# Half-size weight staging, loads issued slot by slot, and norm squares spread over the tile

## The chip, the cores and the metric

The kernel runs on all 8 cores of one Trainium2 chip. Each core takes one of the 8 sequences of the batch and does the whole network on it; the cores exchange nothing. The metric is the device time in microseconds of the slowest core.

## What is computed

A trunk of four residual layers over 2048 positions with 1024 features; everything is float32 outside, and the kernel multiplies in bfloat16.

```python
for i in range(4):
    hn = rms_norm(h, mix_norm[i])
    if i % 2 == 0:   # layers 0, 2: gated convolution
        b, c, x = split(hn @ conv_w_in)             # 1024 -> 3 x 1024
        h = h + (b * conv3(c * x)) @ conv_w_out
    else:            # layers 1, 3: spatial gating in chunks of 128 positions
        u, v = split(hn @ sg_w_in)                  # 1024 -> 2 x 1024
        h = h + (u * (W_s @ layer_norm(v) + b)) @ sg_w_out
    hn = rms_norm(h, ffn_norm[i])
    h = h + (silu(hn @ w_gate) * (hn @ w_up)) @ w_down      # 1024 -> 2816 -> 1024
    h = h + sigmoid(rms_norm(h, ple_norm[i]) @ ple_w_gate) * (p[i] @ ple_w_proj)
return rms_norm(h, final_norm)
```

## The kernel before

Features lie on the 128 partitions in 8 chunks (`KC`), positions on the free axis in 4 tiles of 512 (`NT`, `TT`). The residual `h` (float32), its normed copy `hn` and the intermediate `act` (both bfloat16) stay in on-chip memory the whole time. Only the weights and the PLE input `pT` stream in.

**Order of the work.** The program is a list of blocks, each with its weight loads and a function that emits its instructions. Every engine runs its instructions in the order in which they were added (`Prog.add`), and a wait on a semaphore holds all that stands behind it on that engine. Dependencies are found from keys, such as `("slot", si)` for a weight slot or `("ps", b)` for a PSUM bank. The last loop of `build_program` (L708 to L727) goes through the blocks. Before it emits a block it issues loads, and after it the slots of that block are free again. So a load's DMA and its cast stand in the queues in front of the block that is emitted next. All loads of a block are issued together, when as many slots are free as it has loads.

**Loads.** `load_block` brings one weight tile of up to 128x2048 elements (1 MB of float32) by one DMA on SyncE's queue into one of two staging buffers `stg`. Then one cast to bfloat16 brings it into one of eight slots. Casts go in turn to GpSimd, ScalarE, VectorE and ScalarE (`cast_engs`, L269). The DMA waits until the cast before has emptied its staging buffer; the cast waits for the DMA and until TensorE no longer reads the slot.

**Blocks of a layer.** A conv mixer has four blocks of three loads (C, X and B weights of 256 columns; L420, copies on ScalarE L432, conv steps on VectorE and ScalarE). A gating mixer has a set-up block without slots, which loads the position matrix `wsT` through a staging buffer and masks it on GpSimd (L478, L482); TensorE's first step of the layer (L485) needs it. Then come one block of four loads (v, L512 to L555) and four of one (u, L580, multiply on VectorE L585). `proj_residual` has four loads: for each tile and each of 8 output chunks `dc`, TensorE accumulates 7 or 8 matmuls (L390) into one of two banks and VectorE adds the bank to `h` (L395). The FFN goes through three thirds of 8, 7 and 7 column groups of 128. Each third has three or four blocks of two loads (gate and up; L610, Silu L620 on ScalarE, multiply L624 on VectorE, two pairs of banks) and one `proj_residual` with the rows of `w_down`. The PLE's first block has six loads: four of its gate, `wpp`, and the first tile of `pT`. They are held to the end of the PLE. Tiles 1 to 3 are blocks with one load each (a tile of `pT`). For each of 8 chunks of a tile, TensorE makes the gate (L650) and the projection (L657), ScalarE the Sigmoid (L663), and VectorE a multiply (L666) and the add to `h` (L669).

**Norms.** A norm of a tile is 8 Squares of `h` on ScalarE (L306), 8 matmuls with a constant matrix that sum them over the features (L312, `stats`), Ln and Exp on ScalarE (L318, L321), and 8 products on VectorE (`apply`, L330) that write `hn`. `interleave` spreads the next norm over the projection or PLE that makes its input. In tile `tt`, chunk 3 is followed by the sums of tile `tt - 1`, chunks 4 to 7 by two products each, and chunk 7 by the 8 Squares of tile `tt`. After the last tile its sums and products follow at once.

Of the kernel before, what the change touches and what calls it, by code (L numbers as in the profile page):

```python
# [183 lines left out]
def build_program(T=SEQ, layers=(0, 1, 2, 3), final=True):  # L184
    TT = min(512, T)
    NT = T // TT
# [19 lines left out]
    ple_w_proj = din("ple_w_proj", [DEPTH, PLE, D])  # L206
    outT = nc.dram_tensor("outT", [D, T], F32, kind="ExternalOutput").ap()

    NSLOT = 8
    NSTG = 2  # L210
    SLOT_EL = 2048

    with ExitStack() as es:
        def sb(name, shape, dt):
            return es.enter_context(nc.sbuf_tensor(name, list(shape), dt))

        h = sb("h", [128, KC, T], F32)
        hn = sb("hn", [128, KC, T], BF16)
        act = sb("act", [128, KC, T], BF16)
        slots = [sb("slot%d" % i, [128, SLOT_EL], BF16) for i in range(NSLOT)]  # L220
        stgs = [sb("stg%d" % i, [128, SLOT_EL], F32) for i in range(NSTG)]
        smalls = sb("smalls_sb", [128, NS], F32)
        onesD = sb("onesD", [128, 128], BF16)
        ones1 = sb("ones1", [128, 128], BF16)
# [24 lines left out]
        P = Prog(nc)  # L249
        blocks = []  # L250
# [4 lines left out]
        def tl(tt):  # L255
            return slice(tt * TT, (tt + 1) * TT)
# [7 lines left out]
        for tt in range(NT):  # L264
            P.add("sp", lambda e, tt=tt: e.dma_start(out=h[:, :, tl(tt)], in_=xv[:, :, tl(tt)]),
                  writes=[("h", kc, tt) for kc in range(KC)], dma_key="x%d" % tt)

        state = {"slot": 0, "stg": 0, "cast": 0}
        cast_engs = ("pool", "act", "dve", "act")  # L269

        def load_block(src_ap, shape, si):
            a, b = shape
            n = a * b
            assert n <= SLOT_EL
            gi = state["stg"] % NSTG
            state["stg"] += 1
            ce = cast_engs[state["cast"] % len(cast_engs)]
            state["cast"] += 1
            stg_v = stgs[gi][:, 0:n].rearrange("p (a b) -> p a b", a=a)
            slot_v = slots[si][:, 0:n].rearrange("p (a b) -> p a b", a=a)  # L280
            P.add("sp", lambda e: e.dma_start(out=stg_v, in_=src_ap), writes=[("stg", gi)],
                  dma_key="stg%d" % gi)
            if ce == "act":
                P.add("act", lambda e: e.activation(out=slots[si][:, 0:n], in_=stgs[gi][:, 0:n], func=AF.Copy),  # L284
                      reads=[("stg", gi)], writes=[("slot", si)])
            else:
                P.add(ce, lambda e: e.tensor_copy(out=slots[si][:, 0:n], in_=stgs[gi][:, 0:n]),  # L287
                      reads=[("stg", gi)], writes=[("slot", si)])
            return slot_v, ("slot", si)

        def wview(w2d):
# [2 lines left out]
        cnt = {"sq": 0, "rstd": 0, "hn": 0, "tmp": 0, "g": 0}  # L294

        class Norm:

            def __init__(self, gcol0, to_out=False):
                self.gcol0 = gcol0
                self.to_out = to_out  # L300
                self.ri = {}

            def squares(self, tt):
                for kc in range(KC):
                    wr = [("sq", kc)] + (SCR_KEYS if kc == 0 else [])
                    P.add("act", lambda e, kc=kc, tt=tt: e.activation(  # L306
                        out=sq_t[kc], in_=h[:, kc, tl(tt)], func=AF.Square),
                        reads=[("h", kc, tt)], writes=wr)

            def stats(self, tt):  # L310
                for kc in range(KC):
# [45 lines left out]
        def norm_block(norm):  # L357
# [2 lines left out]
                    norm.whole_tile(tt)  # L360
            add_block([], compute)

        def interleave(after, tt, dc):
            if after is None:
                return
            if tt >= 1:
                if dc == 3:
                    after.stats(tt - 1)
                elif dc >= 4:
                    after.apply(tt - 1, [2 * (dc - 4), 2 * (dc - 4) + 1])  # L370
            if dc == KC - 1:
                after.squares(tt)
                if tt == NT - 1:
                    after.stats(tt)
                    after.apply(tt, range(KC))

        def proj_residual(w2d, nk, after=None):
            wv = wview(w2d)
# [253 lines left out]
        def ple(L, after):  # L632
# [75 lines left out]
        from collections import deque  # L708
        free = deque(range(NSLOT))
        release_at = {}  # L710
        issued = 0
        nblk = len(blocks)
        blocks[0]["views"] = []
        assert not blocks[0]["loads"]
        blocks[0]["compute"]([])
        issued = 1
        for i in range(1, nblk):
            while issued < nblk and (issued <= i or len(free) >= len(blocks[issued]["loads"])):
                b = blocks[issued]
                assert len(free) >= len(b["loads"]), "not enough weight slots"  # L720
                b["slots"] = [free.popleft() for _ in b["loads"]]
                b["views"] = [load_block(ap, shp, si) for (ap, shp), si in zip(b["loads"], b["slots"])]
                release_at.setdefault(issued + b["hold"], []).extend(b["slots"])
                issued += 1
# [60 lines left out]
```

How the kernel before makes its waits and increments, by code:

```python
        def run(engname, eh):  # L132
            known = {}
            for op in per_eng[engname]:
                need = {}
                for d in op.deps:
                    if d.dma_sem is not None:
                        key = ("d", id(d.dma_sem))
                        sem, val = d.dma_sem, d.dma_val
                    else:
                        if self._skip_same_engine(op, d):
                            continue
                        key = ("e", d.eng)
                        sem, val = esem[d.eng], d.seq
                    if known.get(key, 0) >= val:
                        continue
                    if key not in need or need[key][1] < val:
                        need[key] = (sem, val)
                for key, (sem, val) in need.items():
                    eh.wait_ge(sem, val)
                    known[key] = val
                inst = op.emit(eh)
                if op.dma_sem is not None:
                    inst.then_inc(op.dma_sem, 16)
                elif op.signal:
                    inst.then_inc(esem[engname], 1)
```

## Time and profile before

| what | value |
|---|---|
| time of three runs | 3481.83, 3561.57 and 3783.11 us; median 3561.57 us |
| the profiled execution | 3487.85 us |
| its span, slowest core | 3486.3 us (the eight: 3459.4 to 3486.3 us) |
| TensorE matmuls | 3087.7 us busy, 89% of the span, 13988 matmuls |
| VectorE | 1458.7 us busy, 42% |
| ScalarE | 976.1 us busy, 28% |
| GpSimd | 109.2 us busy, 3% |
| DMA | 248.04 MB, 71 GB/s on average |

The profiled execution has a time of its own, 1.6 us above its span; all rows below are from it. Busy time is that of the engine's own instructions; matmuls are pipelined, so one matmul's duration (384 ns on average at L610) is longer than the distance from one to the next.

### The profile page before, as it was taken

Reading aid. Unit: us, or ns where it says so; the run is one execution under the profiler, and the core shown is the slowest. Engines: PE = TensorE matmul, PEld = TensorE weight load, DVE = VectorE, ACT = ScalarE, POOL = GpSimd, SP = SyncE. Lnnn points to the kernel's source line nnn. Section 1 sums busy time; section 2 is a strip of 40 time slices with the busy share of each in tenths; the row PEclk is TensorE's granted clock in tenths of the full one; section 3 lists DMA queues with packets and bytes.
Section 4 is the critical chain, followed back from the end, with each engine's and each line's share of the span. In section 5 each row is a group of like instructions: output and inputs, shape, how many; then the busy total and the mean of one; then the engine's idle time right before and its main releaser. Section 6 shows DMA issues by size and latency. Waiting matters only on the chain.

```text
span 3486.3 us, 39993 instructions; the slowest of 8 cores (3459.4 to 3486.3 us)
## 1 busy us (share of the span) xinstructions
PE 3087.7 (89%) x13988; PEld 1362.1 (39%) x13988; DVE 1458.7 (42%) x2315; ACT 976.1 (28%) x1383; POOL 109.2 (3%) x75
## 2 busy tenths in 40 slices
PE   6999999988499999997799899999685899999976
PEld 2444444433244444443344344444232344444432
DVE  4554223255565232325655523132465552323255
ACT  4333111235323212124432321212353232121244
POOL 0000000000000000000000000000000000000000
PEclk9999999999799999999899999999897999999998
DMA  6221212211321212112122211221103212221112
GB/s 194 85 85 61 85 46 90 71 42 44 109 74 43 87 62 80 58 46 73 36 86 85 89 56 57 71 82 46 63 22 109 73 53 85 65 70 58 46 55 103
DMA packets 231123, 248.04 MB, mean 71 GB/s; under 512 B 3984, under 2 KB 213008, under 8 KB 230928
## 3 DMA queue, kind: packets, MB, share of 16 engines
q1 hardware_dynamic: 230928, 245.48, 21.9%
q8 instruction: 118, 1.93, 0.2%
q14 instruction: 77, 0.63, 0.1%
HBM read 237.07 MB, written 8.39 MB: 70 GB/s over the span
## 4 chain that ended last, share of the span: by engine, by line
PE 73%; DMA 9%; DVE 8%; ACT 6%; issue 4%; SPq 0%; ACTq 0%; DVEq 0%; POOL 0%; POOLq 0%
PE ps L610 32%; PE ps L390 22%; PE ps L420 8%; PE ps L650 4%; PE ps L580 3%; PE ps L312 2%; DMA stg<-ffn_w_down 2%; DVE hn L330 2%; ACT slot L284 2%; DVE act L555 2%; DMA stg<-sg_w_in 1%; DMA stg<-conv_w_in 1%; DMA stg<-pT 1%; DVE stats L520 1%; DMA stg<-ple_w_gate 1%
## 5 line engine op out<-in xcount | busy, mean ns | idle before, releaser
L610 PE MATMUL ps<-hn,slot 128*128 128x512 bf16 x5632 | 1242.2, 384 | 72.8 <-ACT tmpA L620 72.3
L610 PEld LDWEIGHTS ps<-hn,slot 128*128 128x128 bf16 x5632 | 554.8, 99 | 757.7 <-issue 110.9
L390 PE MATMUL ps<-act,slot 128*128 128x512 bf16 x3840 | 841.6, 379 | 10.0 <-DVE h L395 8.1
L624 DVE TENSOR_TENSOR act<-ps,tmpA 128x512 bf16<-128x512 f32 x352 | 241.8, 691 | 989.6 <-PE ps L610 878.8
L390 PEld LDWEIGHTS ps<-act,slot 128*128 128x128 bf16 x3840 | 372.0, 98 | 473.0 <-issue 33.9
L395 DVE TENSOR_TENSOR h<-ps,h 128x512 f32<-128x512 f32 x512 | 353.9, 691 | 416.6 <-PE ps L390 416.5
L620 ACT ACTIVATE tmpA<-ps 128x512 f32<-128x512 f32 x352 | 208.3, 597 | 884.8 <-PE ps L610 876.2
L284 ACT ACTIVATE slot<-stg 128x2048 bf16<-128x2048 f32 (+2 forms) x118 | 208.0, 1762 | 798.3 <-PE ps L390 358.0
L420 PE MATMUL ps<-hn,slot 128*128 128x512 bf16 x1536 | 343.0, 386 | 35.5 <-ACT tmpA L432 15.5
L650 PE MATMUL ps<-hn,slot 128*128 128x512 bf16 x1024 | 262.7, 403 | 58.3 <-ACT tmpA L663 43.1
L330 DVE SCALAR_TENSOR_TENSOR hn<-h,smalls_sb,rstd 128x512 bf16<-128x512 f32 x384 | 269.2, 754 | 46.8 <-ACT rstd L321 46.8
L306 ACT ACTIVATE zbuf<-h 128x512 bf16<-128x512 f32 x416 | 240.6, 623 | 166.5 <-DVE h L395 147.2
L420 PEld LDWEIGHTS ps<-hn,slot 128*128 128x128 bf16 x1536 | 151.6, 99 | 226.7 <-issue 53.9
L287 POOL CAST slot<-stg 128x2048 bf16<-128x2048 f32 (+2 forms) x59 | 104.1, 1764 | 3244.9 <-PE ps L610 788.9
L650 PEld LDWEIGHTS ps<-hn,slot 128*128 128x128 bf16 x1024 | 102.6, 102 | 200.8 <-issue 98.3
L312 PE MATMUL ps<-zbuf,onesD 128*128 128x512 bf16 x416 | 115.7, 400 | 43.2 <-ACT zbuf L306 40.7
L666 DVE TENSOR_TENSOR tmpB<-ps,tmpA 128x512 f32<-128x512 f32 x128 | 88.2, 689 | 132.8 <-ACT tmpA L663 118.1
L657 PE MATMUL ps<-slot 128*128 128x512 bf16 x256 | 80.6, 398 | 57.9 <-ACT slot L284 27.7
L287 DVE CAST slot<-stg 128x2048 bf16<-128x2048 f32 (+2 forms) x59 | 66.7, 1130 | 139.7 <-DMA stg<-sg_w_in 37.9
L580 PE MATMUL ps<-hn,slot 128*128 128x512 bf16 x512 | 117.0, 393 | 6.1 <-DVE act L585 6.1
L512 PE MATMUL ps<-slot,hn 128*128 128x512 bf16 x512 | 118.3, 386 | 0.0
L663 ACT ACTIVATE tmpA<-ps 128x512 f32<-128x512 f32 x128 | 73.3, 595 | 128.9 <-PE ps L650 82.7
(43 smaller groups left out, 944.7 us busy)
## 6 DMA issues: line engine op xcount, KB each, us to landing
stg<-ffn_w_gate SPq DMA_DIRECT2D x40, 1024.0 KB, 5.3
stg<-ffn_w_up SPq DMA_DIRECT2D x40, 1024.0 KB, 7.2
stg<-ffn_w_down SPq DMA_DIRECT2D x32, 896.0 KB, 5.4
stg<-conv_w_in SPq DMA_DIRECT2D x24, 1024.0 KB, 6.4
stg<-ffn_w_down SPq DMA_DIRECT2D x16, 1024.0 KB, 5.9
stg<-ple_w_gate SPq DMA_DIRECT2D x16, 1024.0 KB, 5.7
stg<-sg_w_in SPq DMA_DIRECT2D x16, 1024.0 KB, 7.0
h<-xT SPq DMA_DIRECT2D x4, 2048.0 KB, 19.9
```

Of the source, the lines that this page charges most:

```text
L284: P.add("act", lambda e: e.activation(out=slots[si][:, 0:n], in_=stgs[gi][:, 0:n], func=AF.Copy), reads=[("stg", gi)], writes=[("slot", si)])
L306: P.add("act", lambda e, kc=kc, tt=tt: e.activation(out=sq_t[kc], in_=h[:, kc, tl(tt)], func=AF.Square), reads=[("h", kc, tt)], writes=wr)
L312: P.add("pe", lambda e, kc=kc: e.matmul(ps[:, 7, 0:TT], onesD[:], sq_t[kc], start=(kc == 0), stop=(kc == KC - 1)), reads=[("sq", kc), "one ...
L330: P.add("dve", lambda e, kc=kc, tt=tt, ri=ri: e.scalar_tensor_tensor(out=hn[:, kc, tl(tt)], in0=h[:, kc, tl(tt)], scalar=smalls[:, gcol0 + ...
L390: i = e.matmul(ps[:, b, 0:TT], blk[:, j, di * 128:(di + 1) * 128], act[:, j, tl(tt)], start=(j == 0), stop=(j == nk - 1))
L395: P.add("dve", lambda e, dc=dc, tt=tt, b=b: e.tensor_tensor(out=h[:, dc, tl(tt)], in0=ps[:, b, 0:TT], in1=h[:, dc, tl(tt)], op=ALU.add), r ...
L420: i = e.matmul(ps[:, b, 0:TT], blk[:, kc, ci * 128:(ci + 1) * 128], hn[:, kc, tl(tt)], start=(kc == 0), stop=(kc == KC - 1))
L580: i = e.matmul(ps[:, b, 0:TT], blk[:, kc, ci * 128:(ci + 1) * 128], hn[:, kc, tl(tt)], start=(kc == 0), stop=(kc == KC - 1))
L610: i = e.matmul(ps[:, b, 0:TT], blk[:, kc, fi * 128:(fi + 1) * 128], hn[:, kc, tl(tt)], start=(kc == 0), stop=(kc == KC - 1))
L620: P.add("act", lambda e, b=bG, ti=ti: e.activation(out=tmpA[ti][:], in_=ps[:, b, 0:TT], func=AF.Silu), reads=[("ps", bG)], writes=[("tmpA" ...
L624: P.add("dve", lambda e, b=bU, ti=ti, a=a, tt=tt: e.tensor_tensor(out=act[:, a, tl(tt)], in0=ps[:, b, 0:TT], in1=tmpA[ti][:], op=ALU.mult) ...
L650: i = e.matmul(ps[:, b, 0:TT], blk[:, kc, di * 128:(di + 1) * 128], hn[:, kc, tl(tt)], start=(kc == 0), stop=(kc == KC - 1))
```

## The change

Staging and slots. There are 10 slots, not 8, and the two staging buffers have half their size (1024 float32 per partition, 512 KB in all). `load_block` cuts a load into pieces of up to 1024 elements per partition along its first axis. Each piece has its own DMA and its own cast, and casts go in turn to ScalarE and VectorE; GpSimd casts no more. All pieces of a load write the same slot key. Tiles of 128x1024 or less (a tile of `pT`, the last gate and up loads of the second and third third) stay one piece; the others become two.

Issue. The last loop walks one flat list of all loads. Before a block it issues those that this block needs and that aren't issued yet, and then further ones as long as any slot is free, whichever block they belong to.

Norms. A Square is emitted behind its own chunk (`square_one`). In tile 0 each chunk is followed by its Square. In later tiles chunk 1 is followed by the sums of the tile before and by Squares 0 and 1, and chunks 2 to 7 each by their own Square. The products of the tile before follow chunks 2 and 3 (two each) and 4 to 7 (one each). In the PLE, gate and projection have three banks each, not two.

```diff
-    NSLOT = 8
+    NSLOT = 10
+    STG_EL = 1024
-        stgs = [sb("stg%d" % i, [128, SLOT_EL], F32) for i in range(NSTG)]
+        stgs = [sb("stg%d" % i, [128, STG_EL], F32) for i in range(NSTG)]
-        cast_engs = ("pool", "act", "dve", "act")
+        cast_engs = ("act", "dve")
         def load_block(src_ap, shape, si):
...
+            rows = max(1, STG_EL // b)
+            a0 = 0
+            while a0 < a:
+                a1 = min(a, a0 + rows)
+                m = (a1 - a0) * b
+                gi = state["stg"] % NSTG
...
+                P.add("sp", lambda e, stg_v=stg_v, a0=a0, a1=a1: e.dma_start(out=stg_v, in_=src_ap[:, a0:a1, :]),
+                      writes=[("stg", gi)], dma_key="stg%d" % gi)
+                dst = slots[si][:, a0 * b:a0 * b + m]
...
+                          reads=[("stg", gi)], writes=[("slot", si)])
+                a0 = a1
...
+            def square_one(self, tt, kc):
+                wr = [("sq", kc)] + (SCR_KEYS if kc == 0 else [])
+                P.add("act", lambda e: e.activation(out=sq_t[kc], in_=h[:, kc, tl(tt)], func=AF.Square),
+                      reads=[("h", kc, tt)], writes=wr)
...
+        APPLY_AT = {2: (0, 1), 3: (2, 3), 4: (4,), 5: (5,), 6: (6,), 7: (7,)}
         def interleave(after, tt, dc):
...
+            if tt == 0 or dc >= 2:
+                after.square_one(tt, dc)
             if tt >= 1:
-                if dc == 3:
+                if dc == 1:
                     after.stats(tt - 1)
-                elif dc >= 4:
-                    after.apply(tt - 1, [2 * (dc - 4), 2 * (dc - 4) + 1])
-            if dc == KC - 1:
-                after.squares(tt)
+                    after.square_one(tt, 0)
+                    after.square_one(tt, 1)
+                elif dc in APPLY_AT:
+                    after.apply(tt - 1, APPLY_AT[dc])
...
-                    g = cnt["g"] % 2
+                    g = cnt["g"] % 3
-                    bG, bP = g, 2 + g
+                    bG, bP = g, 3 + g
...
         for i in range(1, nblk):
-            while issued < nblk and (issued <= i or len(free) >= len(blocks[issued]["loads"])):
...
+            while nxt < len(flat) and flat[nxt][0] <= i:
+                assert free, "not enough weight slots"
+                issue_one()
+            while nxt < len(flat) and free:
+                issue_one()
             blocks[i]["compute"](blocks[i]["views"])
```

## Rows read from the trace of the kernel before

PE is TensorE, PEld its weight loads, ACT ScalarE, DVE VectorE, POOL GpSimd and SPq SyncE's DMA queue.

**Rows 1.** TensorE's waits: engine, line, waited for: us in total, times, longest us

```profile
PE ps L485 <- POOL wsT L482: 76.4, 2, 39.0
PE ps L610 <- ACT tmpA L620: 72.3, 18, 13.6
PE ps L650 <- ACT tmpA L663: 43.1, 28, 12.4
```

**Rows 2.** timeline, an FFN boundary: start us, us, engine, operation [idle <-releaser]

```profile
358.80 1.91 ACT L284 ACTIVATE slot<-stg 128x2048 bf16<-128x2048 f32 x1 [5.47 <-DMA stg<-ffn_w_down]
361.34 10.95 PE L610 MATMUL ps<-hn,slot 128*128 128x512 bf16 x50 [1.98 <-ACT tmpA L620]
```

**Rows 3.** chain that ended last, two FFN stretches: start us, us, what xcount

```profile
528.38 34.69 PE ps L610 x160
1363.36 36.38 PE ps L610 x160
```

**Rows 4.** groups by form: casts, table loads: xcount | busy, mean ns

```profile
L284 ACT ACTIVATE slot<-stg 128x1024 bf16<-128x1024 f32 x16 | 16.9, 1057 | 90.1 <-DMA stg<-pT 36.0 <-DMA stg<-ffn_w_up 29.4 <-PE ps L390 19.1
L287 DVE CAST slot<-stg 128x1024 bf16<-128x1024 f32 x8 | 5.5, 688 | 33.3 <-DMA stg<-pT 33.3
L318 ACT ACT_TABLE_LOAD x20 | 25.7, 1283 | 45.3 <-PE ps L312 45.3
```

**Rows 5.** DMA issues of 512 KB: queue, xcount, KB each, median us to landing

```profile
stg<-ffn_w_gate SPq DMA_DIRECT2D x8, 512.0 KB, 3.8
stg<-ffn_w_up SPq DMA_DIRECT2D x8, 512.0 KB, 4.6
stg<-sg_wsT SPq DMA_DIRECT2D x2, 512.0 KB, 5.4
```

**Rows 6.** tile stg, all its DMAs

```profile
DMA to landing us min/median/max: 3.4/5.5/22.6
```

**Rows 7.** timeline, begin of a down projection, then the last gating layer's first u block

```profile
1245.03 0.69 DVE L395 TENSOR_TENSOR h<-ps,h 128x512 f32<-128x512 f32 x1 [0.97 <-PE ps L390]
...
2744.90 1.44 PE L580 MATMUL ps<-hn,slot 128*128 128x512 bf16 x3 [6.14 <-DVE act L585]
```

**Rows 8.** timeline, ScalarE, VectorE and TensorE at the first conv block

```profile
41.29 1.90 ACT L284 ACTIVATE slot<-stg 128x2048 bf16<-128x2048 f32 x1
...
46.79 1.22 DVE L287 CAST slot<-stg 128x2048 bf16<-128x2048 f32 x1
...
61.37 13.89 PE L420 MATMUL ps<-hn,slot 128*128 128x512 bf16 x50 [6.14 <-ACT tmpA L432]
```

**Rows 9.** timeline, first FFN block behind layer 0's conv projection

```profile
290.41 1.89 ACT L284 ACTIVATE slot<-stg 128x2048 bf16<-128x2048 f32 x1
...
295.91 1.22 DVE L287 CAST slot<-stg 128x2048 bf16<-128x2048 f32 x1
...
301.70 2.72 PE L610 MATMUL ps<-hn,slot 128*128 128x512 bf16 x6 [5.80 <-ACT tmpA L620]
```

**Rows 10.** timeline, first PLE: first cast, first multiply, its last add

```profile
770.83 1.89 ACT L284 ACTIVATE slot<-stg 128x2048 bf16<-128x2048 f32 x1
...
794.65 0.69 DVE L666 TENSOR_TENSOR tmpB<-ps,tmpA 128x512 f32<-128x512 f32 x1 [5.65 <-ACT tmpA L663]
...
879.46 0.69 DVE L669 TENSOR_TENSOR h<-h,tmpB 128x512 f32<-128x512 f32 x1
```

**Rows 11.** timeline, two chunks of that PLE: add, Square, Sigmoid, multiply, add

```profile
857.44 0.69 DVE L669 TENSOR_TENSOR h<-h,tmpB 128x512 f32<-128x512 f32 x1
...
858.23 0.63 ACT L306 ACTIVATE zbuf<-h 128x512 bf16<-128x512 f32 x1 [1.01 <-DVE h L669]
858.76 1.07 ACT L663 ACTIVATE tmpA<-ps 128x512 f32<-128x512 f32 x2
859.45 0.69 DVE L666 TENSOR_TENSOR tmpB<-ps,tmpA 128x512 f32<-128x512 f32 x1
...
860.24 0.69 DVE L669 TENSOR_TENSOR h<-h,tmpB 128x512 f32<-128x512 f32 x1
```

More of the change, by code:

```diff
@@ L273, in load_block @@
             n = a * b
[L274 to L279, printed above, removed]
-            slot_v = slots[si][:, 0:n].rearrange("p (a b) -> p a b", a=a)
[L281 to L288, printed above, removed]
+            assert n <= SLOT_EL and b <= STG_EL
+            rows = max(1, STG_EL // b)
[4 more added lines that the diff above has]
+                gi = state["stg"] % NSTG
+                state["stg"] += 1
+                ce = cast_engs[state["cast"] % len(cast_engs)]
+                state["cast"] += 1
+                stg_v = stgs[gi][:, 0:m].rearrange("p (a b) -> p a b", a=a1 - a0)
+                P.add("sp", lambda e, stg_v=stg_v, a0=a0, a1=a1: e.dma_start(out=stg_v, in_=src_ap[:, a0:a1, :]),
+                      writes=[("stg", gi)], dma_key="stg%d" % gi)
+                dst = slots[si][:, a0 * b:a0 * b + m]
+                srcv = stgs[gi][:, 0:m]
+                if ce == "act":
+                    P.add("act", lambda e, dst=dst, srcv=srcv: e.activation(out=dst, in_=srcv, func=AF.Copy),
+                          reads=[("stg", gi)], writes=[("slot", si)])
+                else:
+                    P.add(ce, lambda e, dst=dst, srcv=srcv: e.tensor_copy(out=dst, in_=srcv),
+                          reads=[("stg", gi)], writes=[("slot", si)])
+                a0 = a1
+            slot_v = slots[si][:, 0:n].rearrange("p (a b) -> p a b", a=a)
             return slot_v, ("slot", si)
@@ L301, in __init__ @@
                 self.ri = {}
+            def square_one(self, tt, kc):
+                wr = [("sq", kc)] + (SCR_KEYS if kc == 0 else [])
+                P.add("act", lambda e: e.activation(out=sq_t[kc], in_=h[:, kc, tl(tt)], func=AF.Square),
+                      reads=[("h", kc, tt)], writes=wr)
             def squares(self, tt):
                 for kc in range(KC):
[L305 to L308, printed above, removed]
+                    self.square_one(tt, kc)
             def stats(self, tt):
@@ L365, in interleave @@
                 return
+            if tt == 0 or dc >= 2:
+                after.square_one(tt, dc)
             if tt >= 1:
-                if dc == 3:
+                if dc == 1:
                     after.stats(tt - 1)
-                elif dc >= 4:
-                    after.apply(tt - 1, [2 * (dc - 4), 2 * (dc - 4) + 1])
-            if dc == KC - 1:
-                after.squares(tt)
-                if tt == NT - 1:
-                    after.stats(tt)
-                    after.apply(tt, range(KC))
+                    after.square_one(tt, 0)
+                    after.square_one(tt, 1)
+                elif dc in APPLY_AT:
+                    after.apply(tt - 1, APPLY_AT[dc])
+            if dc == KC - 1 and tt == NT - 1:
+                after.stats(tt)
+                after.apply(tt, range(KC))
         def proj_residual(w2d, nk, after=None):
@@ L710, in build_program, with issue_one @@
         release_at = {}
-        issued = 0
         nblk = len(blocks)
-        blocks[0]["views"] = []
+        flat = [(bi, li) for bi in range(nblk) for li in range(len(blocks[bi]["loads"]))]
+        for b in blocks:
+            b["views"] = [None] * len(b["loads"])
+            b["slots"] = []
+        nxt = 0
+        def issue_one():
+            nonlocal nxt
+            bi, li = flat[nxt]
+            b = blocks[bi]
+            si = free.popleft()
+            ap, shp = b["loads"][li]
+            b["views"][li] = load_block(ap, shp, si)
+            release_at.setdefault(bi + b["hold"], []).append(si)
+            nxt += 1
         assert not blocks[0]["loads"]
         blocks[0]["compute"]([])
-        issued = 1
         for i in range(1, nblk):
-            while issued < nblk and (issued <= i or len(free) >= len(blocks[issued]["loads"])):
[L719 to L724, printed above, removed]
+            while nxt < len(flat) and flat[nxt][0] <= i:
[3 more added lines that the diff above has]
+                issue_one()
             blocks[i]["compute"](blocks[i]["views"])
```

## The prediction

> **What bounds the kernel now.** I read the page first: TensorE is busy for 89% of the span, so only its gaps, some 400 us, can be won, and work that hides beside it costs nothing. Next the waits of TensorE, for who ends those gaps. The two set-ups of the gating layers cost 76.4 us in two waits, the FFN blocks wait 72.3 us in 18 waits for ScalarE's Silu, and the longest PLE wait for a Sigmoid is 12.4 us [rows 1]. None of these names a weight, yet most are weight loads. The timeline of one FFN boundary shows how: casts of prefetched weights stand in ScalarE's and VectorE's in-order queues ahead of the block's own work. The second ScalarE cast waited 5.47 us for its DMA, the Silu behind it came late, TensorE had filled both PSUM bank pairs and stood 1.98 us [rows 2]. So at each boundary it matters how long a chain of landings and casts holds ScalarE and VectorE, against how long TensorE runs on free banks, its cover. 160 matmuls take 34.69 us [rows 3], 0.217 each: an FFN group of 16 takes 3.45 us, two groups cover 6.9; an output projection covers two groups of 8, 3.45 us (of 7: 3.0); a conv block two of 24, 10.4 us.
>
> **The price of a round.** Now two loads of 1 MB stand ready in staging at a boundary. After, staging holds half: two pieces of 512 KB, cast by ScalarE in 1.06 us and VectorE in 0.69 [rows 4]. A boundary that frees two slots issues four pieces: two ready, two to be fetched while the queues stand. A staging buffer is refilled only after its cast, so each further pair costs a round of landing plus cast. The trace has 512 KB loads: medians 3.8 us for the first of two in flight, 4.6 for the second, 5.4 beside bigger transfers [rows 5]; the quickest staging load of all took 3.4 [rows 6]. I take 4.1, between the first two, and keep 3.4 and 5.4 as ends. With 0.1 for the issue a round is 4.9 us on VectorE and 5.3 on ScalarE. Both halves of a slot have one key, so VectorE's half also waits for ScalarE's cast; it waits longer for its DMA, so that costs nothing.
>
> The Trainium skill (DMA: Bandwidth & Descriptors, section Anatomy of one DMA) puts a transfer at about 2.0 us fixed plus its bytes at 436 GB/s: 3.2 us for 512 KB, an estimate, with the fixed part paid twice as often after this change. The rows lie above it; by the page's figure the sum below would be some 80 us smaller.
>
> **Part by part.** The slot rule gives the pieces that are queued before each block; times count from TensorE's end of the block before.
>
> FFN blocks inside a third (36, four pieces). ScalarE's first cast is done by then, as the gate slot is read last one group half earlier; 4.1 landing and 1.06 cast free it at 5.2. VectorE: 0.7 last multiply, 0.7 cast, 4.9 round, free at 6.3. Both lie under 6.9: near nothing, I put 7 us for all. The old waits go: of 72.3 us the four behind a mixer's projection hold about 31 (5.8 three times, and 13.6), leaving 41. After a wait of 2.75 us 160 matmuls took 36.38 instead of 34.69 us (matmuls are slower for a while behind such a wait) [rows 3]; seven such waits go, 12 us. First block behind down projections 1 and 2 (8, six pieces, two rounds): VectorE ends at 10.6, a stall of 2.7, 22 us. Sum 7 - 41 - 12 + 22 = -24.
>
> Down projections 1 and 2 of each FFN (8, four pieces): the wait that takes the old one's place. Now VectorE has no cast at this boundary in half the cases and adds its first group at 1245.03, 2 us into the block [rows 7]. After, it is held until 6.3, and its adds are what frees the two banks: group three starts at 6.9 instead of 3.45 or 3.0, so 3.4 to 3.9 us, 29 in all, with 14 us for slower matmuls behind them: +43. One such wait exists now, at the last gating layer's first u block: behind a VectorE cast that waited for a DMA TensorE stood 6.14 us [rows 7].
>
> Mixer ends. Conv projection (2, six pieces): VectorE ends its conv work 2 us late, cast and two rounds hold it to 12.7, the add ends at 13.4 where group three now starts at about 4.4: +18, and 4 for slower matmuls. First u block (2, eight pieces): 2.2 us of VectorE's own work, a cast, three rounds, the multiply, 18 us less 3.45 of cover, so 14 each, less the 6.14: +22. Conv blocks 2 to 4 (6, six pieces): ScalarE is held to 11 and VectorE to 12.7 against 10.4 of cover, 2.6 each; small waits are there now: +6.
>
> Start. Now ScalarE's first cast is at 41.29, VectorE's, behind the norm products, at 46.79, and TensorE waits until 61.37, with six loads queued [rows 8]. After, ten loads, 20 pieces, stand before the first conv block: 46.8 + 0.7 + nine rounds of 4.9 is 91.6. Either way two groups are done by then: +30. The second conv layer has 14 pieces in front, but its first block's weights came during the PLE: +7.
>
> First FFN block behind a mixer (4, eight pieces). Now 11.3 us pass from ScalarE's first cast (290.41) to TensorE's restart (301.70); VectorE casts behind eight norm products at 295.91 [rows 9]. After, ScalarE's third DMA stands behind VectorE's first refill in SP's queue: 6.2 + 0.5 + two rounds of 5.3 is 17.3, table load and Silu make 19.2, so +7.9 each; one of the four stands 13.6 already: +24.
>
> Gating set-up (2): 14 pieces, not 8 loads, in front of wsT's DMA and its two POOL steps. From TensorE's last matmul VectorE's first cast ends at 9, ScalarE's seventh at 36, wsT is ready 7 us later: 43 where the wait is 39 [rows 1]: +8.
>
> PLE. After, its weights are there at its start; five pieces remain (three pT tiles, one gating or conv load). Now the first cast is at 770.83 and the first multiply at 794.65, 23.8 us [rows 10]; after, norm products 5.6, three casts and two landings on VectorE, 15.9: 8 us less in each of four, and the last layer's 12.4 us wait, for a pT load behind an output store in SP's queue, goes too. Against it stands the squares' new place. Now they come in a burst behind eight Sigmoids. After, each Square waits for its chunk's add and stands in front of the next Sigmoid, so the chunks are one chain: from the add at 857.44 by Square, Sigmoid and multiply to the next add at 860.24 it is 2.80 us [rows 11], where TensorE needs 2.17, and a third pair of banks doesn't shorten a chain. Eight chunks make 22.4, some 23 with Ln, Exp and two table loads of 1.28 [rows 4], so a PLE takes about 93 us from first multiply to last add; the first one takes 85.5 now (794.65 to 880.15) [rows 10]: -32 - 12 + 30 = -14. The other layers are somewhat slower now than the first, so I take -25.
>
> The projections' squares follow each add already; only the wider spreading of the norm products counts, -4. Nobody but the slots waited for POOL's casts: nothing.
>
> Sum: -24 + 43 + 22 + 22 + 6 + 30 + 7 + 24 + 8 - 25 - 4 = +109 us. The profiled execution took 3487.85 us (span 3486.3): the forecast is 3597 us, 3.1% up. The three runs shown have a median of 3561.57 and reach from 3481.83 to 3783.11; the sum is for an execution like the profiled one.
>
> **Rivals.** (1) The halves land quicker. About 93 rounds stand on the path (start 9, second conv 6, set-ups 12, mixer ends and first FFN blocks 34, inner FFN and down 24, PLE 8), so 0.1 us each is 9 us: at 3.4 us 3532, within 2%. For it speaks that only one other piece is in flight, against it the medians. The skill's figure above would give some 3514. (2) They land slower, 5.0 us, as eight cores fetch the same at once: 3681. (3) Faster: were every four-piece boundary covered, the old waits (41 + 12) and PLE starts (44) would go and nothing come for them, some 3390. It decides where VectorE's second cast at a projection ends before 3.45 us, so a half would have to land within 1.3 us; no row is near. (4) The change doesn't load earlier: each slot is refilled as soon as freed, so the window is always full; no chance of its own.
>
> **How the numbers follow.** Forecast 0.55 (3560 to 3640), rival 1 0.25, rival 2 0.1, rival 3 0.1. The ends of the landing time give 3532 and 3718; with the chances the range is 3510 to 3700. About 2% is what a measurement of this kernel can tell from no change: 3418 and 3558. Slower 0.65, within 2% 0.26, faster 0.09.
>
> **What would show it.** Right: the Silu waits where down weights are loaded are gone; the projection waits 3 to 4 us for VectorE's add instead; the first unbroken conv stretch begins near 91 us; PLE chunks come every 2.8 us; 512 KB land in about 4.1. Wrong: no such wait in the projections, halves under 3.5 us, or PLE chunks at 2.2 us.

## The result and the profile after

The changed kernel's ten runs have a median of 3613.55 us, from 3608.88 up; ten runs of the kernel before, made beside them, have 3488.15. The ratio (after to before) is 1.0362, with a 95% interval of [1.0351, 1.0374]: 3.6% slower, +125 us. All ratios below are to the kernel before. Some executions of both kernels were disturbed and lie above all the others; ratios and rows here leave these out, so a median that is named alone can lie above what its ratio says.

The profiled execution has a span of 3611.2 us. The busy times of its page, against the table of before:

```profile
PE 3086.2 (85%) x13988; PEld 1359.3 (38%) x13988; DVE 1523.3 (42%) x2476; ACT 996.6 (28%) x1485; POOL 5.3 (0%) x16
```

TensorE is as busy as before (3086.2 against 3087.7 us), so the whole loss is idle time of TensorE: 525 us where it was 399. The waits say where it lies (engine, line, waited for: us in total, times, longest us):

```profile
PE ps L500 <- POOL wsT L497: 89.7, 2, 45.1
PE ps L625 <- ACT tmpA L635: 76.6, 12, 16.9
PE ps L435 <- ACT tmpA L447: 68.6, 8, 29.6
...
PE ps L665 <- ACT tmpA L678: 64.0, 64, 10.9
PE ps L405 <- DVE h L410: 63.9, 26, 10.2
PE ps L595 <- DVE act L600: 26.1, 2, 13.2
```

Line 500 was 485, 625 was 610 and 665 was 650 in [rows 1]; 435 is the conv block, 405 the projection, 595 the u block. The Silu waits at 625 are fewer and longer (76.6 us in 12, against 72.3 in 18). The projection's wait for VectorE's add at 405, 63.9 us, is new. Before it was:

```profile
PE ps L390 <- DVE h L395: 8.1, 28, 0.5
```

The view of the staging tile `stg` says what the engines of these releasers were waiting for (engine, what it writes, line: idle us, times; then the landings of all its DMAs):

```profile
  DVE slot L294: 548.8, 120
  ACT slot L291: 534.1, 110
...
DMA to landing us min/median/max: 3.1/4.2/19.4
```

For 549 us on VectorE and 534 us on ScalarE a cast stood with its DMA not yet landed, and whatever work of the block was behind it in the queue stood too. In the kernel before, the same view has much less of it on these two engines:

```profile
  ACT slot L284: 357.7, 51
  DVE slot L287: 139.7, 14
```

The landings are 4.2 us in the median. That takes in 32 pieces of 384 KB; the 410 of 512 KB have a median of 4.3 and a minimum of 3.25 us. By tile and size (issues, KB each, median us to landing) they answer to [rows 5]:

```profile
stg<-ffn_w_gate SPq DMA_DIRECT2D x88, 512.0 KB, 4.3
stg<-ffn_w_up SPq DMA_DIRECT2D x88, 512.0 KB, 4.5
...
stg<-conv_w_in SPq DMA_DIRECT2D x48, 512.0 KB, 4.6
```

The timeline shows the four places of the prediction, in order of time: the start, the first FFN block of layer 0, a down projection, and two chunks of the first PLE.

```profile
45.92 0.69 DVE L294 CAST slot<-stg 128x1024 bf16<-128x1024 f32 x1
...
94.56 4.95 PE L435 MATMUL ps<-hn,slot 128*128 128x512 bf16 x16 [29.59 <-ACT tmpA L447]
95.86 0.69 DVE L294 CAST slot<-stg 128x1024 bf16<-128x1024 f32 x1 [4.88 <-DMA stg<-conv_w_in]
...
344.06 1.04 ACT L291 ACTIVATE slot<-stg 128x1024 bf16<-128x1024 f32 x1
349.58 1.06 ACT L291 ACTIVATE slot<-stg 128x1024 bf16<-128x1024 f32 x1 [4.49 <-DMA stg<-ffn_w_up]
357.12 1.06 ACT L291 ACTIVATE slot<-stg 128x1024 bf16<-128x1024 f32 x1 [6.48 <-DMA stg<-ffn_w_down]
363.38 1.06 ACT L291 ACTIVATE slot<-stg 128x1024 bf16<-128x1024 f32 x1 [5.21 <-DMA stg<-ffn_w_down]
366.49 18.68 PE L625 MATMUL ps<-hn,slot 128*128 128x512 bf16 x77 [16.94 <-ACT tmpA L635]
...
640.52 0.69 DVE L294 CAST slot<-stg 128x1024 bf16<-128x1024 f32 x1 [5.08 <-DMA stg<-ffn_w_up]
641.13 1.28 DVE L410 TENSOR_TENSOR h<-ps,h 128x512 f32<-128x512 f32 x2
...
641.96 6.22 PE L405 MATMUL ps<-act,slot 128*128 128x512 bf16 x17 [5.03 <-DVE h L410]
...
893.95 0.69 DVE L684 TENSOR_TENSOR h<-h,tmpB 128x512 f32<-128x512 f32 x1
...
894.74 0.63 ACT L314 ACTIVATE zbuf<-h 128x512 bf16<-128x512 f32 x1 [1.69 <-DVE h L684]
...
895.27 0.58 ACT L678 ACTIVATE tmpA<-ps 128x512 f32<-128x512 f32 x1
895.95 0.69 DVE L681 TENSOR_TENSOR tmpB<-ps,tmpA 128x512 f32<-128x512 f32 x1
896.00 1.89 PE L665 MATMUL ps<-hn,slot 128*128 128x512 bf16 x8 [0.48 <-ACT tmpA L678]
...
896.75 0.69 DVE L684 TENSOR_TENSOR h<-h,tmpB 128x512 f32<-128x512 f32 x1
```

- **Start.** VectorE casts at 45.92 and, nine rounds on, at 95.86: 5.55 us a round. TensorE stands 29.59 us and goes on at 94.56 (61.37 in [rows 8]).
- **First FFN block.** From ScalarE's first cast (344.06) to TensorE's restart (366.49) it is 22.4 us, against 11.3 in [rows 9]. ScalarE's last cast waited 5.21 us for a `w_down` piece that no block in the next 100 us needs.
- **Down projection.** VectorE's second cast waits 5.08 us, and only behind it comes the first add of the projection (641.13; 1245.03 in [rows 7] had no such cast ahead). TensorE, both banks full, waits 5.03 us.
- **PLE.** Add (893.95), Square, Sigmoid, multiply, add (896.75): one chain of 2.80 us, as in [rows 11], but here TensorE stands 0.48 us for it (it waits so 64 times in the 128 chunks of the four PLEs).

To see where the 125 us lie, I cut both spans at VectorE's last add to `h` of each stage and sum over the four layers (the end is 17.1 us in all):

| stage | before | after | difference | forecast |
|---|---|---|---|---|
| mixers | 1030.2 | 1146.7 | +116.5 | +95 |
| FFN | 1967.3 | 2008.3 | +41.0 | +43 |
| PLE | 471.7 | 439.0 | -32.7 | -25 |

The products' -4 of the forecast has no stage of its own.

### The profile page after: what moved, and what is told of

The parts are those of the page before. It is cut to its first block, busy times and chain, and to the rows that moved or that the text cites. A ratio compares the mean times of both kernels' runs of the same rounds, so it can differ in the third digit from the quotient of the medians.

```text
span 3611.2 us, 41455 instructions; the slowest of 8 cores (3591.4 to 3611.2 us)
## 1 busy us (share of the span) xinstructions
PE 3086.2 (85%) x13988; PEld 1359.3 (38%) x13988; DVE 1523.3 (42%) x2476; ACT 996.6 (28%) x1485; POOL 5.3 (0%) x16
## 4 chain that ended last, share of the span: by engine, by line
PE 65%; DVE 13%; DMA 11%; issue 5%; ACT 5%; DVEq 0%; ACTq 0%; SPq 0%; POOL 0%; POOLq 0%
PE ps L625 31%; PE ps L405 22%; PE ps L435 6%; PE ps L595 3%; DMA stg<-ffn_w_down 3%; DVE hn L341 3%; DMA stg<-conv_w_in 2%; DVE tmpB L681 2%; DMA stg<-ffn_w_up 2%; PE ps L323 2%; DVE act L570 2%; DVE h L684 2%; ACT tmpA L678 1%; DVE slot L294 1%; DMA stg<-sg_w_in 1%
## 5 line engine op out<-in xcount | busy, mean ns | idle before, releaser
L625 PE MATMUL ps<-hn,slot 128*128 128x512 bf16 x5632 | 1227.5, 380 | 79.9 <-ACT tmpA L635 76.6
L405 PE MATMUL ps<-act,slot 128*128 128x512 bf16 x3840 | 862.7, 386 | 65.7 <-DVE h L410 63.9
L625 PEld LDWEIGHTS ps<-hn,slot 128*128 128x128 bf16 x5632 | 551.2, 98 | 753.8 <-issue 99.7
L291 ACT ACTIVATE slot<-stg 128x1024 bf16<-128x1024 f32 x220 | 231.5, 1052 | 1088.4 <-PE ps L405 398.7
L435 PE MATMUL ps<-hn,slot 128*128 128x512 bf16 x1536 | 347.5, 388 | 91.8 <-ACT tmpA L447 68.6
L635 ACT ACTIVATE tmpA<-ps 128x512 f32<-128x512 f32 x352 | 206.0, 594 | 726.4 <-PE ps L625 693.0
L294 DVE CAST slot<-stg 128x1024 bf16<-128x1024 f32 (+1 forms) x220 | 147.7, 671 | 595.3 <-DMA stg<-ffn_w_up 154.3
L314 ACT ACTIVATE zbuf<-h 128x512 bf16<-128x512 f32 x416 | 255.3, 626 | 364.9 <-DVE h L684 186.0
L665 PE MATMUL ps<-hn,slot 128*128 128x512 bf16 x1024 | 249.0, 387 | 64.1 <-ACT tmpA L678 64.0
L435 PEld LDWEIGHTS ps<-hn,slot 128*128 128x128 bf16 x1536 | 151.5, 100 | 287.7 <-issue 118.6
L665 PEld LDWEIGHTS ps<-hn,slot 128*128 128x128 bf16 x1024 | 96.6, 99 | 205.2 <-issue 107.0
L595 PE MATMUL ps<-hn,slot 128*128 128x512 bf16 x512 | 119.7, 399 | 26.1 <-DVE act L600 26.1
L684 DVE TENSOR_TENSOR h<-h,tmpB 128x512 f32<-128x512 f32 x128 | 88.6, 693 | 13.3
L323 PEld LDWEIGHTS ps<-zbuf,onesD 128*128 128x128 bf16 x416 | 40.8, 98 | 133.3 <-issue 91.8
L459 ACT ACTIVATE tmpB<-zbuf,smalls_sb 128x512 f32<-128x512 f32 x64 | 46.2, 722 | 154.4 <-DVE zbuf L451 154.4
```

The source lines that it names most:

```text
L291: P.add("act", lambda e, dst=dst, srcv=srcv: e.activation(out=dst, in_=srcv, func=AF.Copy), reads=[("stg", gi)], writes=[("slot", si)])
L314: P.add("act", lambda e: e.activation(out=sq_t[kc], in_=h[:, kc, tl(tt)], func=AF.Square), reads=[("h", kc, tt)], writes=wr)
L323: P.add("pe", lambda e, kc=kc: e.matmul(ps[:, 7, 0:TT], onesD[:], sq_t[kc], start=(kc == 0), stop=(kc == KC - 1)), reads=[("sq", kc), "one ...
L405: i = e.matmul(ps[:, b, 0:TT], blk[:, j, di * 128:(di + 1) * 128], act[:, j, tl(tt)], start=(j == 0), stop=(j == nk - 1))
L435: i = e.matmul(ps[:, b, 0:TT], blk[:, kc, ci * 128:(ci + 1) * 128], hn[:, kc, tl(tt)], start=(kc == 0), stop=(kc == KC - 1))
L595: i = e.matmul(ps[:, b, 0:TT], blk[:, kc, ci * 128:(ci + 1) * 128], hn[:, kc, tl(tt)], start=(kc == 0), stop=(kc == KC - 1))
```

## The experiments

Theory: what costs is a cast whose DMA has not landed, standing in ScalarE's or VectorE's in-order queue in front of a block, and half-size staging makes two such casts out of one. The rivals: the common key of a slot's halves, the loss of GpSimd as a third casting engine, the norms' new place, and small transfers as such.

### One part of the change at a time

**The norms.** Undone in the changed kernel (`a1_old_norms`), and put alone into the kernel before (`b1_norms`):

```diff
-            if tt == 0 or dc >= 2:
-                after.square_one(tt, dc)
...
+                if dc == 3:
                     after.stats(tt - 1)
...
+                elif dc >= 4:
+                    after.apply(tt - 1, [2 * (dc - 4), 2 * (dc - 4) + 1])
+            if dc == KC - 1:
+                after.squares(tt)
...
-                    bG, bP = g, 3 + g
+                    bG, bP = g, 2 + g
```

> The changed kernel with the norms, and the PLE's two pairs of banks, as they were before. If the chain of Square, Sigmoid and add sets the PLE's pace, a PLE falls from 92.5 us (first multiply to last add) to some 86 to 88, four times; the projections' products bunch up again for about +4: 3613 - 20 = 3593 us. If the squares' place were the main loss, the time would come back to near 3500.

> The kernel before with the new norms and the PLE's third pair of banks, loads as before. By the chain of 2.8 us a PLE takes 91 to 93 us where the four take 85.5, 87.5, 88.1 and 97.0 now, less 4 us in the projections: 3488 + 10 to 20 = 3503 us. If the norms were the main loss, 3570 or more.

`a1_old_norms` 1.0383 [1.0356, 1.0411], `b1_norms` 1.0017 [1.0005, 1.003]: nothing to speak of either way; by the profiled executions (3613.31 and 3490.35 us) the expectations missed by 20 and 13 us. By stages, taking the norms' change out of the changed kernel gives back 14.8 us in the PLE, as I had thought, and costs 15.5 elsewhere: the mixers are 8.5 us longer and the FFN 7.0, of which its third third, whose projection carries the next norm, 8.8. So what the norms' change gains in the projections is some 16 us, not 4, and pays for the PLE's chain. That it is the wider spread of the products is argued: the run undoes the squares' place and the third pair of banks as well.

**The issue slot by slot**, alone in the kernel before (`b3_perslot`):

```diff
-            while issued < nblk and (issued <= i or len(free) >= len(blocks[issued]["loads"])):
...
+            while nxt < len(flat) and flat[nxt][0] <= i:
+                assert free, "not enough weight slots"
+                issue_one()
+            while nxt < len(flat) and free:
+                issue_one()
```

> The kernel before with issue slot by slot alone: 8 slots, loads and staging of 1 MB. Two loads are freed and issued at nearly each FFN boundary and both stand ready in staging, so the Silu waits at the loading of the down weights (41 us and 12 us of slower matmuls behind them) go; the start has eight loads in front instead of six, +9: 3488 - 45 = 3443 us. If issuing by slot were itself the loss, as it fills the queues, it would be over 3520.

0.9717 [0.9702, 0.9731], median 3390.66, -99 us: twice the gain that I expected. Of the waits of TensorE:

```profile
PE ps L610 <- ACT tmpA L620: 39.5, 6, 13.6
```

The Silu waits fall from 72.3 us in 18 to 39.5 us in 6 [rows 1]: 33 of the 45 us that the FFN gains. 46 us more come from the PLE, 7 from the mixers. The PLE's was missing in this expectation, though the prediction counts it (44 us): by the code its six loads came in one burst when six slots were free, and now come one by one. The start of the first PLE, from the last add before it to its first multiply, falls from 26.5 to 10.7 us.

**The pieces and the half staging**, alone in the kernel before (`b2_pieces`):

```diff
+    STG_EL = 1024
-        stgs = [sb("stg%d" % i, [128, SLOT_EL], F32) for i in range(NSTG)]
+        stgs = [sb("stg%d" % i, [128, STG_EL], F32) for i in range(NSTG)]
-        cast_engs = ("pool", "act", "dve", "act")
+        cast_engs = ("act", "dve")
```

with the changed kernel's `load_block`.

> The kernel before with pieces of 512 KB, half-size staging and casts on ScalarE and VectorE alone; eight slots, issue by block. A boundary of four loads now has eight pieces, three rounds: 9 us of stall and 1.7 behind it at twelve FFN boundaries instead of about 4, first FFN blocks +8 each, down projections +43, PLE starts +11 each, mixer ends +60: about 3740 us (3680 to 3790), slower than the whole change. If pieces were harmless and the issue by slot the loss, near 3490.

1.1146 [1.1123, 1.1168], median 3894.5: some 400 us more, where I expected 250. Waits and an FFN boundary of its timeline:

```profile
PE ps L619 <- ACT tmpA L629: 191.9, 24, 17.2
...
PE ps L399 <- DVE h L404: 87.5, 40, 16.3
```

```profile
409.92 1.06 ACT L291 ACTIVATE slot<-stg 128x1024 bf16<-128x1024 f32 x1 [3.91 <-DMA stg<-ffn_w_down]
...
414.84 1.06 ACT L291 ACTIVATE slot<-stg 128x1024 bf16<-128x1024 f32 x1 [3.86 <-DMA stg<-ffn_w_down]
...
420.41 1.06 ACT L291 ACTIVATE slot<-stg 128x1024 bf16<-128x1024 f32 x1 [4.51 <-DMA stg<-ffn_w_down]
...
422.10 4.42 PE L619 MATMUL ps<-hn,slot 128*128 128x512 bf16 x10 [9.20 <-ACT tmpA L629]
```

Loads of a whole block are issued together here, eight pieces at one boundary. ScalarE's casts wait 3.91, 3.86 and 4.51 us for their DMAs, one round after the other, and TensorE stands 9.20 us for the Silu behind them. TensorE waits for a Silu 24 times (12 in the change) and for a projection's add 40 times (26). This is the changed kernel's loss without its gain: some +400 and -99 alone, +125 together. The parts don't add. By the code, issuing slot by slot also cuts the number of pieces that stand in front of one block. The change has ten slots too, where both of these runs have eight; what the two more slots are worth was not run by itself.

### The rivals

**A key for each half** (`a3_half_keys`), so that a half waits for its own cast alone:

```diff
+        reads = [x for r in reads for x in
+                 ([r + (0,), r + (1,)] if isinstance(r, tuple) and r[0] == "slot" and len(r) == 2 else [r])]
...
-                          reads=[("stg", gi)], writes=[("slot", si)])
+                          reads=[("stg", gi)], writes=keys)
```

> The changed kernel with a key of its own for each half of a slot, so that VectorE's cast no longer waits for ScalarE's cast of the other half. Its DMA lands later than that cast ends at nearly all places: 3613 us, 0 to 10 less. If that wait held VectorE, 40 us less or more.

1.0366 [1.0341, 1.0391]: as expected, nothing. The halves' common key falls.

**GpSimd casts again** (`a4_pool_casts`), in the changed kernel:

```diff
-        cast_engs = ("act", "dve")
+        cast_engs = ("pool", "act", "dve", "act")
```

> The changed kernel with casts in the old turn: GpSimd, ScalarE, VectorE, ScalarE. VectorE casts one piece of four, but that one has to be fetched, so the projection still waits 2 to 3 us: 3600 us (3580 to 3625). If the cast work that went from GpSimd to the other two were the loss, 3550 or less.

It took 3663.49 and 3666.76 us, some 50 us more than the changed kernel; these are too few for a ratio. I had expected a small gain.

```profile
PE ps L625 <- ACT tmpA L635: 160.9, 45, 21.4
...
PE ps L405 <- DVE h L410: 36.2, 24, 9.8
```

Here the theory's own signature moves: with a smaller share of VectorE's casts the projection's wait falls from 63.9 to 36.2 us, and the Silu waits rise from 76.6 (12) to 160.9 us (45). The third engine doesn't pay for that. ScalarE casts half of the pieces in both kernels, but at an FFN boundary of this trace the second and the fourth, not the first and the third. There its first cast (419.27) follows GpSimd's cast of the same slot's other half (418.14), and its second (425.67) waits 5.34 us for the DMA of the fourth piece: it begins 7.5 us behind the Silu before it (418.21). In the change ScalarE's second cast at that boundary begins 6.2 us behind that Silu (421.52 and 415.37). Whether this order makes up all of the loss was not isolated.

**More staging** (`a2_four_stg`): four buffers of 512 KB each, as many bytes as the two of 1 MB before (the change has two of 512 KB each), with eight slots:

```diff
-    NSLOT = 10
-    NSTG = 2
+    NSLOT = 8
+    NSTG = 4
```

> The changed kernel with four staging buffers of 512 KB and eight slots, so the same memory; pieces, casts and issue by slot stay. If rounds of landing and cast in front of a block are the loss, a four-piece boundary has no round any more: the projection's waits for VectorE's add (63.9 us) go, eight-piece boundaries lose two rounds of three, and the time falls to about 3495 us (3470 to 3530). If small transfers, or casts on only two engines, were the loss, it would stay above 3580.

0.9734 [0.9714, 0.9753], its profiled run 3397.37 us: -215 us against the change by the spans, 98 better than I expected.

```profile
PE ps L625 <- ACT tmpA L635: 39.3, 4, 10.7
...
PE ps L405 <- DVE h L410: 15.7, 18, 6.0
```

With four pieces ready at a boundary a four-piece boundary has no round at all. The projection's wait is 15.7 us, the Silu waits 39.3. Small pieces do no harm where staging holds as much as before: `b3_perslot`, with whole loads and the same staging in bytes, is at 0.9717. Why the gain is 98 us above the expectation was not followed up.

### The place of the casts

**Spread** (`a5_spread`): the changed kernel with the same loads, pieces, staging and slots. A piece (its DMA and cast) that the next block doesn't need is no longer emitted in front of that block. It is kept in a list and emitted behind one of the running block's groups, one piece at most for each 3.4 us of matmuls; only what the next block needs is emitted in front.

```diff
+        pend = []
+        pace = {"acc": 0.0}
+        def flush(bi):
+            while pend and pend[0][0] <= bi:
+                pend.pop(0)[1]()
+        def tick(us):
+            pace["acc"] = min(pace["acc"] + us, 3.4)
+            if pend and pace["acc"] >= 3.4:
+                pend.pop(0)[1]()
+                pace["acc"] = 0.0
...
+            flush(i)
             blocks[i]["compute"](blocks[i]["views"])
...
+                    tick(3.4)
```

> The changed kernel with one thing moved: slots are given out as before, but a piece's DMA and cast are added to the queues between the groups of the running block, at most one each 3.4 us, and only pieces that the next block needs are put in front of it. Transfers, sizes, casts and their engines stay. If what stands in front of a block is the loss, nearly all these waits go: 3340 us (3290 to 3420). If transfers of 512 KB or the cast work were the loss, it would stay above 3560.

0.9254 [0.9235, 0.9272], median 3230.08: 384 us less than the change, from the place of DMA and cast in the queues alone, and 110 less than I expected. Its page, waits, staging tile, and one stretch inside an FFN block:

```profile
PE 3035.4 (94%) x13988; PEld 1352.2 (42%) x13988; DVE 1523.5 (47%) x2476; ACT 996.2 (31%) x1485; POOL 5.3 (0%) x16
```

```profile
PE ps L419 <- DVE h L424: 5.5, 18, 0.5
```

```profile
  ACT slot L304: 98.7, 21
  DVE slot L307: 9.6, 2
```

```profile
537.42 0.60 ACT L653 ACTIVATE tmpA<-ps 128x512 f32<-128x512 f32 x1 [2.86 <-PE ps L643]
537.91 1.05 ACT L304 ACTIVATE slot<-stg 128x1024 bf16<-128x1024 f32 x1
...
543.24 0.68 DVE L307 CAST slot<-stg 128x1024 bf16<-128x1024 f32 x1
```

TensorE is idle for 193 us instead of 525. No Silu wait is left among its waits, and the projection's is 5.5 us. ScalarE and VectorE wait 98.7 and 9.6 us for staging instead of 534.1 and 548.8: in the timeline both casts stand between the block's own Silu and multiply steps and wait for no DMA. The set-up's wait for `wsT` went from 89.7 to 5.5 us: the pieces that stood in front of `wsT` belong to later blocks. In the PLE only the start gains (19.0 to 8.2 us in the first layer); from first multiply to last add it takes 95.4 us where the change took 92.5: its chain is another matter.

**The projections alone** (`a9_proj_spread`): spread as above, but only within the output and down projections.

```diff
-            flush(i)
+            lds = blocks[i]["loads"]
+            proj = len(lds) == 4 and lds[0][1][1] == 256
+            flush(i if proj else nblk)
```

> The changed kernel with spread casts inside the output and down projections alone; all other blocks have all their pieces in front, as in the change. This prices the wait that the prediction put at the down projections (+43 us for eight, and +22 for the two conv projections). If these terms are right: 3613 - 65 = 3548 us (3535 to 3565), with nearly no wait of the projection for VectorE's add. If the wait only moves on to the next FFN block, above 3590.

1.0135 [1.0115, 1.0154], median 3538.72: by the spans (3533.8 and 3611.2 us) -77 us against the change, for a term that the prediction priced at 43 + 22 = 65. By stages the FFN is 57.7 us shorter and the two conv mixers 24.5; the gating mixers are 6.1 longer.

```profile
PE ps L643 <- ACT tmpA L653: 77.0, 12, 17.1
```

The projection's wait for VectorE's add, 63.9 us in the change, is down to 5.1 us in 16 waits; the Silu waits (77.0) and the conv block's (67.5 against 68.6) are where they were. Each wait goes with its own casts.

**Whole loads, spread** (`a8_spread_whole`): the same as `a5_spread` with 1 MB staging buffers, whole loads and eight slots.

```diff
-    NSLOT = 10
+    NSLOT = 8
-    STG_EL = 1024
+    STG_EL = 2048
```

> Spread casts as in a5_spread, but with the sizes of the kernel before: whole loads of 1 MB, two staging buffers of 1 MB, eight slots; casts still on ScalarE and VectorE. If the place of the casts is what counts and the size of a piece only sets the price of a round, sizes no longer matter here: 3255 us (3220 to 3290), the difference from fewer slots at the PLE's end. If 512 KB pieces were better or worse by themselves, 3330 or more, or 3190 or less.

0.9298 [0.9276, 0.9321]: within 0.5% of the pieces. With the casts spread, the size of the transfer hardly counts here. So small transfers as such are not the loss.

**The PLE's chain cut** (`a7_spread_lag`): as `a5_spread`, but each Square one chunk later, so that it never stands in front of the Sigmoid of the chunk whose add it waits for.

```diff
-            if tt == 0 or dc >= 2:
-                after.square_one(tt, dc)
-            if tt >= 1:
-                if dc == 1:
-                    after.stats(tt - 1)
-                    after.square_one(tt, 0)
-                    after.square_one(tt, 1)
+            if tt >= 1 and dc == 1:
+                after.stats(tt - 1)
+            if dc >= 1:
+                after.square_one(tt, dc - 1)
+            if dc == KC - 1:
+                after.square_one(tt, dc)
```

> The kernel with spread casts (a5_spread), with each Square one chunk later: behind the next chunk's Sigmoid and in front of the one after it. If Square, Sigmoid, multiply and add are one chain that sets the PLE's pace, the chain is cut: a PLE falls from 95 us (first multiply to last add) to 80 to 85, so 3230 - 50 = 3180 us (3165 to 3200). If VectorE's own work or the table loads set the pace, the PLE stays at 90 us or more and the time above 3210.

The same kernel again, for an interval:

> The kernel of a7_spread_lag once more, unchanged, timed in five rounds for an interval: 3162 us, a ratio of 0.906 to the kernel before.

`a7_spread_lag` took 3160.47 us at best, some 5 us below the expected range; `a10_again` took 3160.32, with a ratio of 0.9056 [0.9042, 0.907]: 9.4% less than the kernel before and the best here.

```profile
802.46 0.69 DVE L702 TENSOR_TENSOR h<-h,tmpB 128x512 f32<-128x512 f32 x1
...
803.24 0.63 ACT L328 ACTIVATE zbuf<-h 128x512 bf16<-128x512 f32 x1 [0.68 <-DVE h L702]
...
803.78 0.58 ACT L696 ACTIVATE tmpA<-ps 128x512 f32<-128x512 f32 x1
...
805.78 0.69 DVE L702 TENSOR_TENSOR h<-h,tmpB 128x512 f32<-128x512 f32 x1
```

The Square at 803.24 still waits 0.68 us for its add (802.46), but the Sigmoid behind it (803.78) runs two chunks ahead of that add (the next chunk's add comes at 805.78), so ScalarE no longer holds up the next chunk. These two adds are 3.3 us apart all the same, as VectorE makes two norm products (1.41 us) and a cast (0.69) between them; over the whole PLE a chunk takes 78.0 / 32 = 2.4 us. The first PLE takes 78.0 us from first multiply to last add, not 95.4. Over four layers that is the 69 us by which the PLE's stages shrink (411.1 to 342.0).

## Why the prediction was right

Forecast +109 us, measured +125, by the mechanism that it named: rounds of landing and cast in front of a block. By stages it was less exact than the total says: the mixers came 21 us above their forecast, the PLE 8 below, and the FFN's good fit is in part luck, as its terms missed in both directions.

- **FFN, +41 (43).** These five parts are by the time at which the same matmul starts in both kernels. The first blocks behind a mixer cost +30.5 us (24) and down projections 1 and 2 cost +58.4 (43). The other blocks inside a third give back 50.1 (46: 41 of old waits and 12 of slower matmuls behind them, less 7 for new waits, which didn't come). The first blocks behind down projections cost +12.0 (22). The third down projection, with the next norm in it, gives back 9.8, where the sum has only its share of the products' 4. So two terms were 22 us too low, and the other three made good for it.
- **Down projections.** TensorE stands 4.8 to 5.9 us in each of eight (this and the next from one matmul's start to the next's), where I had 3.4 to 3.9: VectorE's add came at 641.13 in the case shown, 7.2 us behind the end of the FFN block's matmuls (633.91) and not 6.3, as the cast ahead of it waited 5.08 us for a DMA that took 4.84 us to land. `a9_proj_spread` measured the whole at 77 us against 65, the FFN's part at 57.7 against 43.
- **First FFN block behind a mixer.** 17.3, 16.3, 16.1 and 15.4 us, 65 in all, against 32.5 before: +33, forecast +24. Two rounds took longer than 5.3 each (casts at 349.58, 357.12 and 363.38: 7.5 and 6.3). SP's queue, which the prediction had in mind, held ScalarE's DMA for only 0.2 us (its staging buffer was free at 350.64, the DMA was issued at 350.84); the DMAs themselves took 6.2 and 5.1 us to land, not 4.1.
- **Mixers, +116.5 (95).** By the time at which the same matmul starts: start +33 (30; TensorE goes on at 94.56 us and VectorE's tenth cast ends at 96.6, not at 91.6, as its rounds took 5.55 us and not 4.9), first block of the second conv layer +11 (7), conv blocks 2 to 4 +16 (6), conv projections +23 (22; TensorE stands 10.6 us in each), set-ups +13.5 (8; 90 against 76 us of waits), u blocks +23 (22; 13.4 and 13.6 us), the rest -3. No term of this stage has the wrong sign, and each is short; the largest miss is the small waits of the conv blocks.
- **The landing.** I took 4.1 us; for 512 KB the median is 4.3, and 4.6 for the conv loads of the start. By the prediction's 9 us for each 0.1 us of landing, 0.2 us would be some 18 us, about the 16 that are missing in all; as the stages miss in both directions, no run shows that this is what they are. The figure of the Trainium skill (DMA: Bandwidth & Descriptors, Anatomy of one DMA) gives an estimate of 3.2 us, but the Trainium skill gives it for DMAs on GpSimd's path. Here, on SyncE's queue, the quickest 512 KB took 3.25 us and the median is 4.3, so it comes near the quickest landing and not the usual one, and the forecast that hung on it (3514) didn't come.
- **PLE.** 92.5, 92.9, 92.8 and 90.6 us from first multiply to last add, against 93; the starts give back 43 us (44); the sum is -33, as the later layers were slower before than the first (97.0 us in the last). **Products**: some -16, not -4, with the reservation made at `a1_old_norms`, and inside the other stages.
- **Rivals.** Rival 3 needed every four-piece boundary covered; the FFN's are, the projections' are not, and `a5_spread` shows what covering all would have been worth with casts moved, not quicker landings. Rivals 1 and 2 needed landings of 3.4 and 5.0 us; the median is 4.3.

That GpSimd's casts would be missed by nobody was right: `a4_pool_casts` is slower with them. The gains in the sum, 53 us of old waits and slower matmuls in the FFN and 44 us of PLE starts, are what the slot-by-slot issue is worth by itself: `b3_perslot` measured -45 in the FFN, -46 in the PLE and -99 in all. The change has that gain and spends it, and 125 us more, on rounds in front of its blocks.

## What to carry to other kernels

Before a block, count the loads beyond those that staging holds ready, times landing and cast, on each casting engine, and set it against the time that TensorE can run on free banks; what is over is a wait, and it shows as a wait for a Silu or an add, not for a weight. Then don't shorten the rounds, move them: a cast emitted behind a running group, where its data has landed, made TensorE wait for no Silu here and for hardly any add (1.0362 to 0.9254 with the same pieces). Or keep as much ready in staging as a boundary frees (0.9734 with four buffers). The same goes for any step that waits for another engine, such as a Square behind an add: keep it out of the place in front of the next chunk's first step.

## What the runs showed of the hardware

A long wait here cost more than itself. Granted clock in stretches around the first FFN block's wait (from:to in us; then length, busy us and counts of the engines, granted clock, DMA share, GB/s):

```profile
344.00:349.50 5.50, 5.50 (x26) 2.34 (x24) 5.25 (x8) 1.09 (x2) 0.00 (x0) 1.00 0.33 95
...
354.00:358.00 4.00, 0.00 (x0) 0.00 (x0) 0.69 (x1) 0.89 (x1) 0.00 (x0) 0.50 0.46 153
...
366.50:370.50 4.00, 4.00 (x10) 1.45 (x11) 1.89 (x3) 0.56 (x2) 0.00 (x0) 0.52 0.74 239
...
374.00:378.00 4.00, 4.00 (x20) 1.84 (x19) 0.69 (x1) 1.13 (x2) 0.00 (x0) 1.00 0.01 4
```

In the wait the granted clock falls from full (2.4 GHz) to 0.50 (1.2 GHz), and in the first 4 us in which TensorE works again it is 0.52: 10 matmuls instead of the 20 of the 4 us from 374. So this wait costs some 2 us on top. The down projection's 5.03 us wait is like it: 10 matmuls from 642 to 646 us at a clock of 0.50. TensorE's busy time for the same 13988 matmuls goes the same way: 3151.2 us in `b2_pieces`, which waits most (mean granted clock 0.910), 3086.2 in the changed kernel (0.940) and 3035.4 in `a5_spread` (0.983). In the kernel before, behind the 2.75 us wait from which the prediction took its slower matmuls, the clock was 0.70 and then 0.54 in the next 2.6 and 2.0 us. After the 1.98 us wait of [rows 2], 17 matmuls ran in the next 3.7 us at a clock of 1.00: that wait cost nothing more.
